# Encoder block on eight cores: head transfers in one ordered list, 256-token norm slices, rotary tables spread on chip

### What does this kernel compute?

```python
h = rms_norm(x, norm_gain)                      # x: (4, 2048, 2048) f32
proj = h @ w_in                                 # 11776 columns
qa, ka, va, ga, qb, kb, vb, gb, za, zb = split(proj)
qa = axial_rotary(rms_norm(qa, q_norm_gain), row_id, col_id)   # 8 heads of 128
ka = axial_rotary(rms_norm(ka, k_norm_gain), row_id, col_id)   # 2 kv heads
ya = grid_gqa_attention(qa, ka, va) * silu(ga)                 # dense, bidirectional
qb, kb = partial_rotary(qb, pos), partial_rotary(kb, pos)      # 3 groups of 4 heads
yb = mix(dilated_band_attention(qb, kb, vb)) * silu(gb)        # 3 windows and dilations
merged = sigmoid(za + bias_a) * (ya @ w_branch_a) + sigmoid(zb + bias_b) * (yb @ w_branch_b)
return rms_norm(x + merged @ w_out, final_norm_gain)
```

### Which lines change?

- The first transfers of x and weights stand in one list, and each waits for the one two places ahead of it to have landed. The three small loads go to the GpSimd queue.
- All of x is normed in slices of 256 tokens, and the k and v projections follow those slices.
- The axial tables, 2 MB read in four loads, become one load of 64 KB (32 values by row or 64 by column for each channel) and eight copies that spread it: six on VectorE, two on ScalarE.
- A ScalarE Ln is put at the very start, which has its function table loaded there.
- The scheduler's estimates for transfers (two queues that share a rate) and start times are new, and the bonuses of several streams change.

```diff
-        self.te = {e: 0.0 for e in ENGS}
-        self.dma_free = 0.0
+        self.te = {e: 0.4 for e in ENGS}
+        self.te["sp"] = 1.0
+        self.dq = {"sp": [], "pool": []}
...
-        self.te[eng] = start + 0.06
+        self.te[eng] = start + (0.45 if eng == "sp" else 0.55)
...
-        self.dma_free = max(self.dma_free, start) + n / 300000.0
         ent[1] += 16
-        tok = (ent[0], ent[1], None, "d_" + semname, self.dma_free + 2.0)
+        tok = [ent[0], ent[1], None, "d_" + semname, 0.0]
+        self.dq[eng].append([self.te[eng], n, tok])
+        self.flow()
...
+    def flow(self):
...
+            rate = {e: 290000.0 if len(act) == 1 else 290000.0 * (0.68 if e == "sp" else 0.32) for e in act}
...
-    ropeA_d = din("ropeA", [2, 128, T])
+    ropeA_d = din("ropeA", [128, 2, 64])
...
+        HU = []
+        for n_ in (256, 256, 256, 256, 256, 256, 256, 256):
+            g_ = HU[-1][0][-1] + 1 if HU else 0
+            HU.append((tuple(range(g_, g_ + n_ // 128)), 128 * g_, n_))
...
+        def xload(g, after=()):
+            S.dma("sp", XB[g], xt_d[g].rearrange("p (k n) -> p k n", k=XB[g].shape[1]), "x%d" % XBUF[g], reads=list(after), writes=XK[g])
...
-        def rope_load(s):
-            sl = slice(512 * s, 512 * (s + 1))
-            S.dma("sp", rope[:, :, sl], ropeA_d.rearrange("a p t -> p a t")[:, :, sl], "c_rope%d" % s, writes=[rope_all[s]])
+        def rope_tables():
+            for i in range(4):
+                p0 = 32 * i
+                out = rope[p0:p0 + 32].rearrange("p a (r c) -> p a r c", c=64)
+                if i % 2 == 0:
+                    src_ = rsm[p0:p0 + 32, :, 0:32].unsqueeze(3).to_broadcast([32, 2, 32, 64])
+                else:
+                    src_ = rsm[p0:p0 + 32].unsqueeze(2).to_broadcast([32, 2, 32, 64])
+                for a in range(2):
+                    if i == 3:
+                        ACT(out[:, a], src_[:, a], AF.Copy, ["rsm"], ["rope2"])
+                    else:
+                        CP(out[:, a], src_[:, a], ["rsm"], rope_all)
...
-        S.dma("sp", gnt[:], gn_d, "c_gnt", writes=["gnt"])
-        S.dma("sp", qkg[:], qkg_d, "c_qkg", writes=["qkg"])
...
-        for g in range(2):
-            xload(g)
-        w_issue()
-        w_issue(XK[0])
-        xload(2)
-        xload(3)
-        w_issue(XK[1])
-        w_issue(XK[1])
-        for g in range(4, 8):
-            xload(g)
-        rope_load(0)
-        rope_load(1)
-        w_issue(XK[7])
-        w_issue(XK[7])
+        ACT(stat[:, 0:1], one_t[:], AF.Ln, ["one"], ["pre"])
+        S.dma("pool", rsm[:], ropeA_d, "c_rsm", writes=["rsm"])
+        S.dma("pool", gnt[:], gn_d, "c_gnt", writes=["gnt"])
+        S.dma("pool", qkg[:], qkg_d, "c_qkg", writes=["qkg"])
+        gone = []
+        for it in ['x0', 'x1', 'w', 'w', 'x2', 'x3', 'x4', 'x5', 'w', 'w', 'x6', 'x7', 'w', 'w']:
+            after = gone[-2] if len(gone) >= 2 else ()
+            if it[0] == "x":
+                g_ = int(it[1:])
+                xload(g_, after)
+                gone.append(XK[g_])
+            else:
+                gone.append([("w", wslot_of(wstate["issued"]))])
+                w_issue(after)
+
+        rope_tables()
...
-        HU = [((2 * u, 2 * u + 1), 256 * u, 256) for u in range(4)] + [((8, 9, 10, 11), 1024, 512), ((12, 13, 14, 15), 1536, 512)]
...
-                    if g == 5 or g == 9:
-                        rope_load(2 if g == 5 else 3)
...
-        X.spawn(head_sums(), 0.3, "sums")
+        X.spawn(head_sums(), 0.6, "sums")
         X.spawn(head_scale(), 0.5, "scale")
-        X.spawn(k_proj(), 0.1, "k")
+        X.spawn(k_proj(), 0.0, "k")
         X.spawn(v_proj(), 0.08, "v")
-        X.spawn(attA_PV(), 0.03, "PV")
+        X.spawn(attA_PV(), 0.06, "PV")
```

More of the change, by code:

```diff
@@ L143, in dma @@
         return tok
+    def flow(self):
+        qs = {e: self.dq[e][-14:] for e in self.dq}
+        left = {e: [j[1] for j in qs[e]] for e in qs}
+        pos = {e: 0 for e in qs}
+        now = 0.0
+        while any(pos[e] < len(qs[e]) for e in qs):
+            heads = [e for e in qs if pos[e] < len(qs[e])]
+            act = [e for e in heads if qs[e][pos[e]][0] <= now]
+            later = [qs[e][pos[e]][0] for e in heads if qs[e][pos[e]][0] > now]
+            if not act:
+                now = min(later)
+                continue
+            rate = {e: 290000.0 if len(act) == 1 else 290000.0 * (0.68 if e == "sp" else 0.32) for e in act}
+            t, e1 = min((now + left[e][pos[e]] / rate[e], e) for e in act)
+            if later and min(later) < t:
+                t, e1 = min(later), None
+            for e in act:
+                left[e][pos[e]] -= rate[e] * (t - now)
+            now = t
+            if e1 is not None:
+                qs[e1][pos[e1]][2][4] = now + 2.0
+                pos[e1] += 1
     def alias(self, new_key, old_keys):
@@ L365, in build_nc @@
         mb = sb("s_mb", [128, 32], F32)
+        rsm = sb("s_rsm", [128, 2, 64], F32)
         eps_t = sb("s_eps_t", [128, 1], F32)
@@ L497, in build_nc, with narrow @@
         XNEXT = {max(j for j in range(g) if XBUF[j] == XBUF[g]): g for g in range(8, 16)}
-        def halves(ap):
-            return ap if ap.shape[1] == 8 else ap.rearrange("p k (u n) -> p (k u) n", n=256)
-        XB = [halves(xbs[i]) if g < 8 else xbs[i] for g, i in enumerate(XBUF)]
+        HU = []
+        for n_ in (256, 256, 256, 256, 256, 256, 256, 256):
+            g_ = HU[-1][0][-1] + 1 if HU else 0
+            HU.append((tuple(range(g_, g_ + n_ // 128)), 128 * g_, n_))
+        XN = [u_[2] for u_ in HU for g in u_[0]]
+        UEND = [u_[0][-1] + 1 for u_ in HU for g in u_[0]]
+        def narrow(ap, n):
+            return ap if ap.shape[2] <= n else ap.rearrange("p k (u n) -> p (k u) n", n=n)
+        XB = [narrow(xbs[i], XN[g]) for g, i in enumerate(XBUF)]
         XK = [xbk[i] for i in XBUF]
@@ L505, in build_nc @@
         X = Streams(S)
-        def xload(g):
-            S.dma("sp", XB[g], xt_d[g].rearrange("p (k n) -> p k n", k=XB[g].shape[1]), "x%d" % XBUF[g], writes=XK[g])
-        def rope_load(s):
-            sl = slice(512 * s, 512 * (s + 1))
-            S.dma("sp", rope[:, :, sl], ropeA_d.rearrange("a p t -> p a t")[:, :, sl], "c_rope%d" % s, writes=[rope_all[s]])
+        def xload(g, after=()):
[13 more added lines that the diff above has]
+                        CP(out[:, a], src_[:, a], ["rsm"], rope_all)
         def split2(ap, n):
             return ap.rearrange("p (u n) -> p u n", n=n)
-        S.dma("sp", gnt[:], gn_d, "c_gnt", writes=["gnt"])
-        S.dma("sp", qkg[:], qkg_d, "c_qkg", writes=["qkg"])
         MEMSET(ones_t[:], 1.0, ["ones"], eng="dve")
@@ L572, in head_scale @@
                 bank = X.flags[("ss", u)] - 1
-                rs_ = rsx[:, 256 * (u % 2):256 * (u % 2) + 256] if n == 256 else rsx[:]
-                rkey = ["rs%d" % (u % 2)] if n == 256 else ["rs0", "rs1"]
+                rs_ = rsx[:, 256 * (u % 2):256 * (u % 2) + n] if n <= 256 else rsx[:]
+                rkey = ["rs%d" % (u % 2)] if n <= 256 else ["rs0", "rs1"]
                 ACT(rs_, pb[bank][:, 0:n], AF.Ln, [PS(bank), "eps"], rkey, scale=1.0 / D, bias=eps_t[:, 0:1])
@@ L643, in rope_post @@
             yield from X.alloc("t1")
-            TT(t1, qn, rope[:, 0, t0:t0 + 512], ALU.mult, ["qn", ("rope", t0 // 512)], ["t1"])
+            TT(t1, qn, rope[:, 0, t0:t0 + 512], ALU.mult, ["qn", ("rope", t0 // 512), "rope2"], ["t1"])
             yield
             yield from X.alloc("t2")
-            TT(t2[0:64], qn[64:128], rope[64:128, 1, t0:t0 + 512], ALU.mult, ["qn", ("rope", t0 // 512)], ["t2a"])
+            TT(t2[0:64], qn[64:128], rope[64:128, 1, t0:t0 + 512], ALU.mult, ["qn", ("rope", t0 // 512), "rope2"], ["t2a"])
             yield
-            TT(t2[64:128], qn[0:64], rope[0:64, 1, t0:t0 + 512], ALU.mult, ["qn", ("rope", t0 // 512)], ["t2b"])
+            TT(t2[64:128], qn[0:64], rope[0:64, 1, t0:t0 + 512], ALU.mult, ["qn", ("rope", t0 // 512), "rope2"], ["t2b"])
             X.free("qn", 0)
@@ L669, in k_proj @@
                     kb.append((yield from X.alloc("pj", 1)))
-                n = 256 if s < 2 else 512
-                for tt in range(0, 512, n):
+                for gs, u0, n in HU:
+                    if u0 // 512 != s:
+                        continue
+                    tt = u0 - t0
                     for q in range(4):
-                        yield from ge("sc", (4 * s + 2 * (tt // 256) + q // 2 + 1) if s < 2 else 4 * s + q + 1)
+                        yield from ge("sc", gs[min(len(gs) - 1, (4 * q + 3) * len(gs) // 16)] + 1)
                         for kvh in range(2):
@@ L680, in k_proj @@
                     fork(rope_post(kb[kvh], t0, 1, kaTs[kvh][:, t0:t0 + 512], ("kaT", kvh, s), always,
-                                   partial(X.setf, ("k", kvh, s))), 0.3, "kpost")
+                                   partial(X.setf, ("k", kvh, s))), 0.1, "kpost")
                 yield
@@ L689, in v_proj @@
```

(30 more changed lines are left out.)

### Where does the old version spend its time?

The page is one execution under the profiler, slowest core; times in us unless marked ns, Lnnn a source line. Parts: engine busy times, 40 slices in busy tenths (PEclk is TensorE's granted clock), DMA queues, the critical chain, the costliest instruction groups (busy, mean ns, idle before and its releaser), DMA issues.

```text
span 1172.4 us, 17560 instructions; the slowest of 8 cores (1166.3 to 1172.4 us)
## 1 busy us (share of the span) xinstructions
PE 1125.9 (96%) x5844; PEld 556.0 (47%) x5956; DVE 608.5 (52%) x942; ACT 507.4 (43%) x907; POOL 79.2 (7%) x163
## 2 busy tenths in 40 slices
PE   3899999999999999999999999999999999999996
PEld 1655544444444544544554455444444444444443
DVE  2589878888886555663754654421212122122155
ACT  3465688888886444543543543411111111111232
POOL 0000000000000000000000000011111111010000
PEclk9999999999999999999999999999999999999999
DMA  9956512222232424333323420155656645449433
GB/s 221 261 183 158 106 19 37 37 37 37 37 73 38 89 37 72 55 55 55 57 53 55 70 36 1 19 95 89 117 88 115 103 69 87 70 93 247 129 144 144
DMA packets 30040, 102.18 MB, mean 87 GB/s; under 512 B 3456, under 2 KB 7552, under 8 KB 26880
## 3 DMA queue, kind: packets, MB, share of 16 engines
q0 software_dynamic: 20304, 63.27, 32.8%
q1 hardware_dynamic: 9648, 37.78, 9.6%
HBM read 155.90 MB, written 8.39 MB: 140 GB/s over the span
## 4 chain that ended last, share of the span: by engine, by line
PE 90%; DVE 3%; DMA 3%; issue 2%; ACT 1%; ACTq 0%; SPq 0%; DVEq 0%; POOLq 0%
PE pb L218 90%; DVE s_hT L218 2%; DVE s_arena L218 1%; DMA s_wsl<-w_in 1%; DMA s_yaT<-xt 1%; DMA s_rope<-ropeB 1%; ACT s_arena L218 1%; ACT s_rs L218 0%; DVE s_yaT L218 0%; ACT s_stat L218 0%; SPq L218 0%; DVEq L216 0%; ACTq L1439 0%; ACT s_gain L218 0%; ACTq L216 0%
## 5 line engine op out<-in xcount | busy, mean ns | idle before, releaser
L218 PE MATMUL pb<-s_hT,s_wsl 128*128 128x512 bf16 (+1 forms) x3445 | 747.8, 367 | 15.2 <-DVE s_hT L218 8.0
L218 PEld LDWEIGHTS pb<-s_hT,s_wsl 128*128 128x128 bf16 x3520 | 336.4, 98 | 377.2 <-issue 20.8
L218 ACT ACTIVATE s_arena<-pb 128x512 bf16<-128x512 f32 (+5 forms) x472 | 264.4, 575 | 266.3 <-PE pb L218 210.7
L218 DVE TENSOR_TENSOR s_arena<-pb,s_arena 128x512 f32<-128x512 f32 x112 | 88.9, 794 | 289.5 <-PE pb L218 283.0
L218 ACT ACTIVATE s_arena<-pb,s_mb 128x512 f32<-128x512 f32 x64 | 44.0, 687 | 250.3 <-PE pb L218 250.2
L218 PE MATMUL pb<-s_arena 128*128 128x512 bf16 (+3 forms) x692 | 134.7, 305 | 2.0 <-DVE s_arena L218 1.3
L218 DVE TENSOR_TENSOR s_arena<-s_arena 64x512 bf16<-64x512 f32 (+2 forms) x128 | 100.6, 786 | 21.7 <-ACT s_arena L218 14.7
L218 POOL DMA_DIRECT2D s_wsl<-w_in x92 | 48.7, 530 | 825.7 <-PE pb L218 775.8
L218 DVE TENSOR_TENSOR s_arena<-s_arena,s_rope 128x512 f32<-128x512 f32 (+3 forms) x136 | 89.8, 660 | 4.1 <-DVE s_arena L218 0.5
L218 PEld LDWEIGHTS pb<-s_arena 128*128 128x128 bf16 x704 | 59.8, 98 | 57.0 <-issue 1.8
L218 DVE TENSOR_TENSOR s_gain<-s_gain 128x512 f32<-128x512 f32 x96 | 66.3, 691 | 22.6 <-ACT s_gain L218 12.9
(11 more groups left out here) (71 smaller groups left out, 604.5 us busy)
## 6 DMA issues: line engine op xcount, KB each, us to landing
s_wsl<-w_in POOLq DMA_DIRECT2D x92, 512.0 KB, 5.2
y<-s_arena SPq DMA_DIRECT2D x14, 512.0 KB, 2.8
s_yaT<-xt SPq DMA_DIRECT2D x6, 1024.0 KB, 12.1
s_arena<-xt SPq DMA_DIRECT2D x4, 1024.0 KB, 25.1
s_wsl<-wba POOLq DMA_DIRECT2D x16, 256.0 KB, 3.7
s_hT<-xr SPq DMA_DIRECT2D x4, 1024.0 KB, 15.9
s_hT<-wout POOLq DMA_DIRECT2D x8, 512.0 KB, 33.9
s_ybT<-xt SPq DMA_DIRECT2D x2, 1024.0 KB, 21.8
```

What stands on the lines that cost most here:

```text
L218: ins = getattr(engine, fn[0])(**fn[1])
```

### How fast was the old version?

| | |
|---|---|
| time, median of 3 runs | 1177.59 us (1177.51 to 1177.87) |
| time of the profiled execution | 1174.25 us |
| its span, slowest core | 1172.4 us (cores: 1166.3 to 1172.4) |
| TensorE (PE) busy | 1125.9 us, 96% of the span |
| VectorE (DVE) busy | 608.5 us, 52% |
| ScalarE (ACT) busy | 507.4 us, 43% |
| GpSimd (POOL) busy | 79.2 us, 7% |
| read from HBM, written | 155.90 MB, 8.39 MB |

### What did the forecast say?

TensorE was taken as the bound, busy 96%, waiting only in the first 60 us. Start 3.5, slices about 4.5, weights 1 and half a microsecond more were taken as 9 us off 1177.6: 1168.5 us, range 1163 to 1176.

### Faster or slower?

New time over old: 0.9943, so faster.

The change makes the kernel faster by about half a per cent: 1178.49 us before, 1172.53 us after (medians of 20 runs each), a ratio of 0.9943 with a 95% interval of 0.9932 to 0.9953. In a second comparison, beside the experiments, the ratio was 0.9967 (0.9956 to 0.9978): 1175.03 before (23 runs), 1170.96 after (7). The forecast was 1168.5 us, within 1163 to 1176. The profiled execution after took 1173.17 us, only 1.1 less than the one before; its cores span 1163.4 to 1171.5 us, against 1166.3 to 1172.4 before. So the two traces show places where the kernels differ, and the runs show the gain.

The account below looks back on a forecast made before the run.

Parts of the forecast that it names:

- The start 3.5 us earlier, since the first pieces have the engines to themselves: Kernel start, TensorE's 16.1 us wait for ScalarE's squares: 3.5 us less, as weights no longer share engines with first x.
- At most 1 us of the spreading reaches the first slice: Table copies on idle VectorE (six, at most 2.2 us each) and ScalarE (two, 1.9 us): at most 1 us delay.
- 4.5 of 8.0 us of waits for normed slices gone, and 1 us for weights: First 60 us, TensorE's waits: about 4.5 of 8.0 us for normed slices and 1 of 1.4 us for weights gone.
- the prediction's own way to be slower: Two transfers leave engines unfilled, x at 220 not 285 GB/s, and new priorities open gaps behind: about 1182 us, chance 0.09.
- 7 us of traffic saved, not all of which counts: Between x pieces: 2 MB of rotary tables gone, 7 us at 285 GB/s, partly uncounted as TensorE was full from 60 us.

### Why was the prediction right in its time and wrong in its places?

The time came out at 1172.5 us, inside 1163 to 1176, faster as forecast. The gain was about 6 us by those medians (4 us in a second comparison) where 9 were forecast.

**The main cause of the measured gain is the order of instructions that the scheduler builds with its new estimates and bonuses. At the same transfers the order moves the time by half a per cent, as much as the whole gain; the waits of the list are worth 1.3 us, and an earlier start nothing.** Two runs show the first. With the list's waits taken from the transfers but every engine's order kept, the kernel took 1172.3 us, 1.3 more than the changed kernel beside it (1171.0; before 1175.0), so some two thirds of the gain in time stay without the list. With the same transfers and the order that the scheduler builds for them, it took 1178.1 us, slower than before (1175.2 beside it). And with only the estimates and bonuses put back, the list, the slices and the on-chip tables together took 1187.5 us, 1% slower than before. The parts were no sum: each of four undone alone ended above the kernel before (1.0019 to 1.0099), and each undoing also moved the order.

Two limits belong to this. The time is the slowest core's. The mean of the eight cores was 1169.6 us before, 1169.0 with the list's waits out and 1167.0 in the changed kernel: there the list's waits carry 2.0 of 2.6 us. What stays without them is for the most part a slowest core that stands 1.5 us above the mean instead of 3.1; why it does is open. And the kernel without the list's waits still has the narrow slices and the on-chip tables, so its gain over the kernel before can't be given to the order by runs alone. The traces speak for the order: that kernel's idle time from 20 to 104 us, where slices and tables are at work, is as before (9.9 against 10.2 us on the mean core), and the one stretch where it has clearly less is 600 to 800 us (0.6 against 2.8), behind both; mixer A takes as much back (3.3 against 1.1). What the slices and the tables are worth at an unchanged order was not tried.

Step by step:

- *The start 3.5 us earlier, since the first pieces have the engines to themselves: failed.* The first matmul begins at 16.0 us as it did at 16.1. Piece 0 was there before 8.3 us, but the small table landed only at 9.9 us, and two ScalarE copies of 1.9 us that wait for it stand ahead of the first square, a wait that the sum did not have.
- *At most 1 us of the spreading reaches the first slice: the wrong question.* Both engines were idle, as the prediction said, but idle in an order: what stands first in an engine's queue and waits for a transfer blocks all behind it. With these two copies moved back the first matmul began at 10.3 us, and the time stayed (0.9971 against 0.9967): ScalarE then waited 4.5 us for piece 1, and piece 2 came at 25.4 us instead of 26.7. So the term was wrong twice: the start did not come earlier, and it would not have counted. (Four times the 691 ns that the prediction goes by are 2.8 us for a VectorE copy, not its 2.2; a copy took 1.22, so its bound held.)
- *4.5 of 8.0 us of waits for normed slices gone, and 1 us for weights: right there, and partly paid back.* On the slowest cores they fell from 8.0 to 1.9 and from 1.4 to 0.5 us, but waits for squares grew from 16.3 to 22.6 us, as the list left the DMA engines at 194 and 234 GB/s where they had moved 269 and 285. That is the prediction's own way to be slower, two transfers under way too few, and it came true in part. Over 20 to 104 us the eight cores were idle 1.5 to 2.5 us less on average.
- *7 us of traffic saved, not all of which counts:* how much of it counts stays open. With the 2 MB loaded again, and the order changed with it, the first matmul came at 8.9 us and the kernel was still 0.5% slower than the changed one, with idle time in the head (10.7 us) and again at 745 us, which the transfers don't reach.
- *What the sum did not have:* everything behind the head. Mean idle time of TensorE in mixer A (104 to 400 us) rose by 2.3 us, and that from 600 to 800 us, nearly all of it at the end of mixer B 745 us in, fell from 2.8 to 0.6 us, with the granted clock from 745 to 755 us at 1.00 instead of 0.83 on the slowest cores. On the mean core that last place alone is about as large as the whole net fall in idle time (1.4 to 2.4 us). That it is a cause and not only a place is argued from the traces: moving eight matmuls there in the kernel before moved the wait with them (3.1 us) and priced nothing.

The range held in part by luck. The terms of the sum add up to 9.5 us (9 were taken); of these 3.5 for the start did not come, the head gave 1.5 to 2.5 on the mean core, gains and losses behind the head, which the sum did not have, nearly cancelled there, and the slowest core came nearer to the mean.

### What carries over to other kernels?

Where a scheduler fixes the order of all engines by estimates, a change of the transfers is two changes: cost the new order as well, and test a part by taking its waits out while the order stays (here that turned a loss of 0.28% into a gain of 0.22%). Where the slowest core is the metric, read the mean core beside it: the two divided the gain differently here. An engine that is idle is not free for an instruction that waits for a transfer: ask what stands behind it in that engine's queue. And before counting an earlier start, look for what arrives next; here a start 5.7 us earlier was worth nothing.

### What did the runs show of the hardware?

- A load of 64 KB by the GpSimd queue took 8.3 us from issue to landing while 1 MB pieces by the SyncE queue were under way, two at its issue; one of 512 KB, issued at 8.27 us beside the second piece, took 7.9 us. The Trainium skill ("DMA: Bandwidth & Descriptors", section "Anatomy of one DMA — SWDGE (gpsimd) path") fits a DMA on this path with about 2.0 us and its bytes at 436 GB/s, by which 64 KB would be some 2.2 us, an estimate; the trace, with company on the engines, shows nearly four times that, and the measurement decides.
- A VectorE copy of 32 partitions x 2048 f32 from a broadcast source took 1.22 us, ScalarE's 1.91 us; the prediction had allowed 2.2 us for the former.
- After waits of 2.6 us at 744 us, 63 matmuls of 128x512 took 15.66 us in the kernel before; at the rate of the changed kernel there (eight started within 1.72 us, from 746.65 to 748.37) they would take 13.6. On this core the waits cost 2.6 us and the lower clock behind them (0.83 from 745 to 755 us) about 2, an estimate from these rows; five of the eight cores had much the same waits (2.3 us) and kept their clock at 1.00.
